# Router tiles and half of the first block's gates beside the output projection, one gate group behind every pair of experts

**Profiler page.** The page is one execution under the profiler, slowest core; times in us unless marked ns, Lnnn a source line. Parts: engine busy times, 40 slices in busy tenths (PEclk is TensorE's granted clock), DMA queues, the critical chain, the costliest instruction groups (busy, mean ns, idle before and its releaser), DMA issues.

```text
span 4114.5 us, 65139 instructions; the slowest of 8 cores (4089.9 to 4114.5 us)
## 1 busy us (share of the span) xinstructions
PE 3103.9 (75%) x19067; PEld 1874.7 (46%) x19368; DVE 2665.6 (65%) x9016; ACT 1287.3 (31%) x2039; POOL 307.2 (7%) x254
## 2 busy tenths in 40 slices
PE   6574578888267706888788878878887787887898
PEld 1132332222045503556456556546555555555665
DVE  0186566777225478887787788777787688688511
ACT  0154437777133303123123123113213213213211
POOL 0143251110011000000000000000000000000000
PEclk9786699999678855999999999999999999999999
DMA  8944679556944210766766766766775775685697
GB/s 224 188 93 72 101 105 139 77 77 82 112 118 139 113 56 35 255 213 208 248 224 203 250 224 205 252 219 201 245 251 174 228 268 176 220 280 183 222 310 274
DMA packets 200473, 747.76 MB, mean 182 GB/s; under 512 B 21433, under 2 KB 23737, under 8 KB 193725
## 3 DMA queue, kind: packets, MB, share of 16 engines
q1 hardware_dynamic: 188370, 657.57, 48.7%
q0 software_dynamic: 6864, 80.22, 15.3%
q10 hardware_dynamic: 4896, 5.77, 0.4%
HBM read 781.18 MB, written 109.63 MB: 217 GB/s over the span
## 4 chain that ended last, share of the span: by engine, by line
PE 44%; DVE 26%; issue 10%; DMA 10%; ACT 5%; POOL 2%; SPq 1%; DVEq 1%; ACTq 0%; POOLq 0%
PE psum L806 13%; PE psum L818 12%; PE psum L786 4%; DVE arena L1520 3%; DVE arena L1519 3%; DMA arena<-sd 2%; PE psum L736 2%; DMA arena<-x 2%; ACT arena L1029 2%; PE psum L661 2%; DVE arena L1493 2%; PE psum L674 2%; DMA arena<-tabu 1%; PE psum L474 1%; DMA x1d<-arena 1%
## 5 line engine op out<-in xcount | busy, mean ns | idle before, releaser
L818 PE MATMUL psum<-arena 128*128 128x512 bf16 x3858 | 969.2, 390 | 209.3 <-DVE arena L1582 129.3
L806 PE MATMUL psum<-arena 128*128 128x256 bf16 x8192 | 1006.1, 277 | 13.1 <-DMA arena<-tabu 12.5
L806 PEld LDWEIGHTS psum<-arena 128*128 128x128 bf16 x8192 | 822.2, 101 | 188.7 <-issue 27.2
L1133 ACT ACTIVATE arena<-psum 128x512 bf16<-128x512 f32 x512 | 305.6, 597 | 1315.9 <-PE psum L806 1292.4
L818 PEld LDWEIGHTS psum<-arena 128*128 128x128 bf16 x4096 | 402.8, 100 | 607.4 <-issue 249.4
L1519 DVE TENSOR_SCALAR arena<-arena 128x128 bf16<-128x128 bf16 x2048 | 504.5, 246 | 208.4 <-PE psum L786 198.7
L1520 DVE TENSOR_SCALAR arena<-arena 128x128 bf16<-128x128 bf16 x2048 | 626.1, 306 | 0.2 <-issue 0.2
L786 PE MATMUL psum<-arena 128*128 128x128 bf16 x2048 | 311.6, 332 | 212.4 <-DVE arena L1520 211.0
L1117 ACT ACTIVATE arena<-psum 128x512 bf16<-128x512 f32 x512 | 287.7, 595 | 493.4 <-PE psum L786 493.2
L1582 DVE TENSOR_TENSOR arena<-arena 128x512 bf16<-128x512 bf16 x512 | 214.3, 419 | 246.0 <-ACT arena L1133 238.2
L786 PEld LDWEIGHTS psum<-arena 128*128 128x128 bf16 x2048 | 220.4, 132 | 310.0 <-issue 270.3
(11 more groups left out here) (219 smaller groups left out, 3071.4 us busy)
## 6 DMA issues: line engine op xcount, KB each, us to landing
arena<-tabu SPq DMA_DIRECT2D x512, 512.0 KB, 4.9
arena<-tabv SPq DMA_DIRECT2D x512, 512.0 KB, 5.0
tabu<-put POOLq DMA_DIRECT2D x16, 2048.0 KB, 24.1
tabv<-pvt POOLq DMA_DIRECT2D x16, 2048.0 KB, 40.4
arena<-w_mod SPq DMA_DIRECT2D x12, 2048.0 KB, 14.1
arena<-x SPq DMA_DIRECT2D x32, 512.0 KB, 4.1
sd<-arena SPq DMA_DIRECT2D x16, 1024.0 KB, 5.1
arena<-sd SPq DMA_DIRECT2D x16, 1024.0 KB, 6.6
```

Of the source, the lines that this page charges most:

```text
L806: ins = pe.matmul(pa[:, j, :], lhsT=k.U[i % NR][:, j, dc, :], rhs=k.h2X[b % 2][:, dc, :], start=dc == 0, stop=dc == 7)
L818: ins = pe.matmul(k.pbank(2 * t + half), lhsT=k.W[i % NR][:, j, t * 128:(t + 1) * 128], rhs=k.V[i % NR][:, j, half * 512:(half + 1) * 512] ...
L1133: act.activation(out=k.gel[i % NR].rearrange("p a t -> p (a t)"), in_=k.pbank(4 + i % 2), func=AF.Gelu).then_inc(k.s("X_gel"), 1)
```

**Old kernel.**

| what | value |
|---|---|
| time, median of 3 | 4111.4 us (4108.44 to 4442.73) |
| profiled execution, its own time | 4116.01 us |
| its span, slowest core | 4114.5 us |
| busy: PE, DVE, ACT, POOL | 75%, 65%, 31%, 7% |
| blocks' output sums (POOL) begin | 1961.38, 2282.66 us |
| a block of Q begins its queries | 1205.31, 1243.14, 1280.90 us |
| stretch 1230 to 1260, in Q | PE busy 23.21, DVE 17.70, ACT 10.86 us |
| stretch 1290 to 1320, in Q | PE busy 19.75, DVE 10.97, ACT 12.12 us |
| gate multiply, L1582, 512 of it | 419 ns each |
| `hidden`, L806 (128x256); `outer`, L818 (128x512) | 277 ns; 390 ns each |
| router and gates of the first block alone | about 1447 to 1631 us |

**Reference program.**

```python
x = x + mod[:, 2] * (concat(ret_lat, diff_lat) @ w_out)
h2 = modulate(x, norm2_g, mod[:, 3], mod[:, 4])
x = x + mod[:, 5] * peer_ffn(h2, w_query, sub_keys, expert_u, expert_v)

def block_fn(hb):                       # PEER_HEADS 8, NKEYS 128, TOPK 16, 16384 experts
    q = (hb @ w_query).reshape(t, PEER_HEADS, 2, PEER_HALF)
    s = jnp.einsum('thpc,hpnc->thpn', q, sub_keys)
    v1, i1 = lax.top_k(s[:, :, 0], PEER_TOPK)
    v2, i2 = lax.top_k(s[:, :, 1], PEER_TOPK)
    cand = (v1[..., :, None] + v2[..., None, :]).reshape(t, PEER_HEADS, PEER_TOPK * PEER_TOPK)
    best, pos = lax.top_k(cand, PEER_TOPK)
    gate = jax.nn.softmax(best, axis=-1)
    act = jax.nn.gelu(jnp.einsum('thkd,td->thk', expert_u[experts], hb))
    return jnp.einsum('thk,thkd->td', gate * act, expert_v[experts])
```

**Patch.**

- The two first router tiles (turns 0 and 1) are done wholly inside Q, and 42 of the 64 gate groups of the first block as well; 22 groups are left behind Q.
- The router runs as one sequence of 16 tiles ("turns"), ahead of the groups by more than a block: three in block 0, two in blocks 1 to 5, one in block 6, at about two steps a pair.
- From block 1 on, one group stands behind every pair; in block 0 there are 32 groups in pairs 16 to 39 and 32 in the rest.
- G is laid out by tile of 128 tokens, so the gate multiply reads it with one more dimension; `outer` waits for the four sums of the block before one by one. Buffers are moved, and loads of expert tables may start when Q's scores are done.

```diff
         S = Alloc(AR, 22 * KBY, 150 * KBY)
-        self.G = [S.get([128, TB], BF16) for _ in range(2)]
+        self.G = [S.get([2, 128, 128], BF16) for _ in range(2)]
...
 RSTEPS = 57
-R_PAIRS = 38
-
-
-def route_steps_at(p):
-
-    n = 2 * RSTEPS
-    return min(n, (p + 1) * n // R_PAIRS) - min(n, p * n // R_PAIRS)
-
-
-def groups_at(p):
-
-    first, last = R_PAIRS, NPAIR - 1
-    upto = lambda q: 0 if q < first else min(NGRP, (q - first + 1) * NGRP // (last - first))
-    return range(upto(p - 1) if p else 0, upto(p))
+NTURN = NT
+TGRP = NGRP // 2
...
+Q_STEPS = {2: 30, 3: 27, 4: 19, 5: 19, 6: 19}
+Q_PLACES = {b: (2, 3, 4, 7, 9, 11, 13, 15) for b in range(3, 7)}
+Q_PLACES[7] = (0, 1, 3, 4, 6, 7, 9, 11, 13, 15)
...
+Q_FIRST = {b: sum(len(Q_PLACES[c]) for c in range(3, b)) for b in range(3, 9)}
...
+def q_groups(b, place):
+
+    if b not in Q_PLACES or place not in Q_PLACES[b]:
+        return ()
+    return (Q_FIRST[b] + Q_PLACES[b].index(place),)
...
+def x_turns(b):
+
+    at = ((2, 0, 14), (3, 17, 20), (4, 40, 21)) if b == 0 else ((2 * b + 3, 1, 28), (2 * b + 4, 33, 28))
+    return [t for t in at if t[0] < NTURN]
...
+def steps_at(b, p):
+
+    n = 0
+    for r, first, pairs in x_turns(b):
+        if first <= p < first + pairs:
+            n += (p - first + 1) * RSTEPS // pairs - (p - first) * RSTEPS // pairs
+    return n
...
+def groups_at(b, p):
+
+    if b + 1 >= NBLK:
+        return range(0)
+    if b > 0:
+        return range(NGRP * (b + 1) + p, NGRP * (b + 1) + p + 1)
+    at = lambda q: 0 if q < 16 else (q - 15) * TGRP // 24 if q < 40 else TGRP + (q - 39) * TGRP // 24
+    return range(NGRP + (at(p - 1) if p else 0), NGRP + at(p))
 
...
@@ -810,11 +881,13 @@
         b, p = i // NPAIR, i % NPAIR
         pe.wait_ge(k.s(f"ld_V{i % NR}"), 16 * (i // NR + 1))
         pe.wait_ge(k.s("X_W"), i + 1)
-        if p == 0 and b >= 1:
-            pe.wait_ge(k.s("X_sum"), 4 * b)
+        if i == 0:
+            pe.wait_ge(k.s("Q_gated"), 2 * NT)
         for j in range(2):
             for t in range(2):
                 for half in range(2):
...
@@ -825,16 +898,16 @@
             hidden(i)
         if i >= 2:
             outer(i - 2)
-        if b + 1 < NBLK:
-            if p == R_PAIRS // 2 + 2:
-                pe_route(pe, k, 2 * b + 2)
-            if p == R_PAIRS + 1:
-                pe_route(pe, k, 2 * b + 3)
-            for g in groups_at(p - 1) if p else ():
-                pe_group(pe, k, NGRP * (b + 1) + g)
-            if p == NPAIR - 1:
-                for g in groups_at(p):
-                    pe_group(pe, k, NGRP * (b + 1) + g)
+        if i < NSTEP:
+            for g in groups_before(i):
+                pe_group(pe, k, g)
+            for r in turned_at(b, p):
+                pe_route(pe, k, r)
+
+
+def groups_before(i):
+
+    return groups_at((i - 1) // NPAIR, (i - 1) % NPAIR) if i else ()
...
@@ -1508,29 +1588,29 @@
 
 def dve_group(v, k, n):
 
-    q = n % NGRP
-    if n % NGRP == 0:
-        v.wait_ge(k.s("R_iT"), 2 * (n // NGRP) + 2)
+    r, q = n // TGRP, n % TGRP
+    if q == 0:
+        v.wait_ge(k.s("R_iT"), r + 1)
     if n >= 2:
         v.wait_ge(k.s("O_mm"), n - 1)
-    iT = k.iT[q // 32]
+    iT = k.iT[r % 2]
     for j in range(4):
-        t = (4 * q + j) % 128
+        t = 4 * q + j
         v.tensor_scalar(out=k.OA[n % 2][:, j, :], in0=k.iotaB, scalar1=iT[:, 0, t:t + 1], scalar2=None, op0=ALU.is_equal)
         ins = v.tensor_scalar(out=k.OB[n % 2][:, j, :], in0=k.iotaB, scalar1=iT[:, 1, t:t + 1], scalar2=iT[:, 2, t:t + 1],
                               op0=ALU.is_equal, op1=ALU.mult)
     ins.then_inc(k.s("O_AB"), 1)
 
 
...
@@ -1542,6 +1622,10 @@
                             in1=k.gate1[:, half * 512:(half + 1) * 512], op=ALU.mult).then_inc(k.s("Q_gated"), 1)
         if j == 0:
             continue
+        b = tt // 2
+        made = range(Q_FIRST[b - 1], Q_FIRST[b]) if b - 1 in Q_PLACES else range(0)
+        for g in made[:Q_EARLY]:
+            dve_group(v, k, g)
         for t in (tt - 1, tt):
             one = slice(t, t + 1)
             v.wait_ge(k.s("Q_rs"), t + 1)
@@ -1550,11 +1634,12 @@
             if t >= 2:
                 v.wait_ge(k.s("Q_tr"), t - 1)
             v.tensor_tensor(out=k.qh[t % 2], in0=k.qtmp[t % 2], in1=k.shift2, op=ALU.add).then_inc(k.s("Q_h2"), 1)
-        if tt >= 7:
-            for _ in range(11):
-                next(first)
-    for _ in first:
-        pass
+        for g in made[Q_EARLY:]:
+            dve_group(v, k, g)
+        for _ in range(Q_STEPS.get(b, 0)):
+            next(steps)
+    for g in range(Q_FIRST[7], NGRP):
+        dve_group(v, k, g)
 
 
...
 def dve_X(v, k, own):
-    for n in range(NGRP):
-        dve_group(v, k, n)
-    steps = iter(())
+    steps = dve_turns(v, k, own, range(2, NTURN))
     for i in range(NSTEP):
         b, p = i // NPAIR, i % NPAIR
         if p == 0:
             v.wait_ge(k.s("O_G"), NGRP * (b + 1))
-            steps = both_tiles(v, k, own, b + 1) if b + 1 < NBLK else iter(())
         v.wait_ge(k.s("X_gel"), i + 1)
         if i >= NR:
             v.wait_ge(k.s("X_out"), i - NR + 1)
-        v.tensor_tensor(out=k.W[i % NR].rearrange("p a t -> p (a t)"), in0=k.gel[i % NR].rearrange("p a t -> p (a t)"),
-                        in1=k.G[b % 2][:, 2 * p:2 * p + 2, :].rearrange("p a t -> p (a t)"), op=ALU.mult).then_inc(k.s("X_W"), 1)
+        v.tensor_tensor(out=k.W[i % NR].rearrange("p a (s t) -> p a s t", s=2), in0=k.gel[i % NR].rearrange("p a (s t) -> p a s t", s=2),
+                        in1=k.G[b % 2][:, :, 2 * p:2 * p + 2, :].rearrange("p s a t -> p a s t"), op=ALU.mult).then_inc(k.s("X_W"), 1)
         if b >= 1 and p == 1:
             dve_sum(v, k, b - 1)
-        for _ in range(route_steps_at(p)):
-            next(steps, None)
-        if b + 1 < NBLK:
-            for g in groups_at(p):
-                dve_group(v, k, NGRP * (b + 1) + g)
+        for _ in range(steps_at(b, p)):
+            next(steps)
+        for g in groups_at(b, p):
+            dve_group(v, k, g)
     dve_sum(v, k, NBLK - 1)
...
```

More of the change, by code:

```diff
@@ L176, in views @@
         self.ess = [S.get([16], F32) for _ in range(2)]; self.ers = [S.get([16], F32) for _ in range(2)]
-        S = Alloc(AR, 90 * KBY, 109 * KBY)
+        S = Alloc(AR, 54 * KBY, 86 * KBY)
         self.ET = [S.get([1024], BF16) for _ in range(NET)]
         self.facc = [S.get([512], F32) for _ in range(2)]; self.fz1 = S.get([512], F32)
-        S = Alloc(AR, 178 * KBY, 200 * KBY)
         self.fy0 = S.get([512], F32); self.fy1 = S.get([512], F32); self.fz0 = S.get([512], F32); self.frz = S.get([512], F32)
+        S = Alloc(AR, 190 * KBY, 206 * KBY)
         self.fr = S.get([512], F32); self.fy = S.get([512], F32); self.fsq = S.get([512], F32); self.fz2 = S.get([512], F32)
         self.frs = S.get([512], F32); self.epsm = S.get([128], F32)
[L186 to L189, removed]
+        self.wqb = Alloc(AR, 86 * KBY, 118 * KBY).get([8, 2048], BF16)
+        self.skT = Alloc(AR, 118 * KBY, 122 * KBY).get([16, 128], BF16)
+        self.wo = Alloc(AR, 122 * KBY, 138 * KBY).get([8, D], BF16)
+        S = Alloc(AR, 138 * KBY, 183 * KBY)
         self.qx = [S.get([D], F32) for _ in range(2)]
         self.qh = [S.get([D], BF16) for _ in range(2)]
-        S = Alloc(AR, 125 * KBY, 174 * KBY)
-        self.qtmp = [S.get([D], F32) for _ in range(2)]
         self.h2T = [S.get([8, TB], BF16) for _ in range(2)]
@@ L196, in views @@
         self.sco = [S.get([2048], F32) for _ in range(2)]
-        S = Alloc(AR, 180 * KBY, 207 * KBY)
+        S = Alloc(AR, 199 * KBY, 207 * KBY)
+        self.qtmp = [S.get([D], F32) for _ in range(2)]
+        S = Alloc(AR, 183 * KBY, 199 * KBY)
         self.SA = S.get([2048], F32)
[L200 to L203, removed]
+        self.v16 = S.get([16, 16], F32); self.ix = S.get([16, 16], U32); self.ixf = self.ix.bitcast(F32)
+        self.best = S.get([8, 16], F32); self.pos = S.get([8, 16], U32); self.pa = S.get([8, 16], U32)
+        self.paf = self.pa.bitcast(F32); self.pbf = self.pos.bitcast(F32)
         self.gexp = S.get([8, 16], F32); self.gsum = S.get([8], F32)
@@ L211, in views @@
         self.h2X = [S.get([8, TB], BF16) for _ in range(2)]
+        self.ot = [S.get([512], F32) for _ in range(2)]
         self.OA = [S.get([4, 128], BF16) for _ in range(2)]; self.OB = [S.get([4, 128], BF16) for _ in range(2)]
         S = Alloc(AR, 22 * KBY, 150 * KBY)
-        self.G = [S.get([128, TB], BF16) for _ in range(2)]
+        self.G = [S.get([2, 128, 128], BF16) for _ in range(2)]
         S = Alloc(AR, 150 * KBY, 180 * KBY)
@@ L266, with gates_at, turned_at @@
 RSTEPS = 57
-R_PAIRS = 38
-def route_steps_at(p):
-    n = 2 * RSTEPS
-    return min(n, (p + 1) * n // R_PAIRS) - min(n, p * n // R_PAIRS)
-def groups_at(p):
-    first, last = R_PAIRS, NPAIR - 1
-    upto = lambda q: 0 if q < first else min(NGRP, (q - first + 1) * NGRP // (last - first))
-    return range(upto(p - 1) if p else 0, upto(p))
+NTURN = NT
```

(137 more changed lines are left out.)

30 lines of the change are left out of this document (16 added, 14 removed).

**Forecast.** From its first expert block on, the kernel was taken as bound by the sum of two engines taking turns, TensorE and VectorE. 4111 - 165 - 59 + 26 - 60 = 3853 us, with coupling 3870, range 3800 to 3970.

**Effect.** New time over old: 0.948, so faster.

The changed kernel takes 0.948 of the time before (95% interval 0.946 to 0.950): its runs took 3889.6 and 3901.9 us, against 4108.4 to 4111.5 us.

The account below looks back on a forecast made before the run.

Parts of the forecast that it names:

- four terms: Whole kernel: blocks 1 to 5 165 us less, block 6 59 less, block 0 26 more, beside the projection 60 less.
- coupling: Whole kernel: a little added to the summed 3853 us, giving the forecast of 3870 us.
- Blocks 1 to 5: 56 pairs at VectorE's 4.4 us, 8 at TensorE's 3.9, 10 us boundary: 288 us a block, 165 less in all.
- 10 us for the boundary: Blocks 1 to 5: 10 us at the boundary, included in the forecast 288 us a block.
- Block 6: Block 6, with one router tile: about 262 us, 59 less.
- Block 0: Block 0, with three router tiles: 3 x 71 + 98 + 27 + 20 of waits is 357 us, 26 more.
- Beside the projection: Ahead of block 0: 42 groups and both tiles go beside the projection, 22 groups stay alone; about 60 us saved.
- The stage's overflow: Beside the projection: VectorE, about half busy in blocks of 37.8 us, overflows by some 80 us.
- The other side: Blocks 1 to 5: 5.4 us in all 64 pairs, 355 us a block, kernel near 4240 us; slower given 0.02.

**Why the prediction was right.**

The forecast was 3870 us, the kernel took 3889.6 and 3901.9; its four terms had the right sign, and each was off by 7 to 21 us. What it lacked was the name of the wait that would go. Some of the nearness is luck: the terms promised 258 us and the profiled spans differ by 226, the 17 us that the forecast added for coupling, with no row behind them, made up half of the gap, and 9 us of the 226 came from a stretch ahead of the projection, where it expected nothing and where the cores of one profile lie 20 us apart.

**The main cause: spreading the gate groups.** The kernel before made all 64 groups of the next block in 26 of a block's 64 pairs, two or three in a pair, with two buffers for the one-hot matrices. VectorE then waited for TensorE's products 28.2 us a block (112.8 us in four blocks), and this wait is gone with one group behind every pair. A pair with two groups took 4.35 us, TensorE's own work; a pair with three took 6.50, since the third was made and multiplied one engine after the other. With nothing but the bunching put back, and with it the router's steps crowded into the first 38 pairs (and, in another stage, the first block's groups moved behind the projection), the wait returned, 28.1 us a block, and a block went from 292 to 319 us, against 321.7 before the change. Bunching alone took the kernel to 4063.5 us, in one run.

**Blocks 1 to 5, predicted 33 us less each, measured 29.7.** The forecast priced a pair by VectorE: 0.42 us for the multiply, 2.5 for two router steps, 1.5 for a group, 4.4 in all, over TensorE's 3.9. It took for granted that the two engines would no longer wait for each other, without naming the wait that would go. The ledger of waits bears it out, and adds one that the sum had not: with one group behind every pair, the multiply waits 22 us a block for gelu or the last copy into G, 16 more than before. Some 19 of the 22 lie in the eight pairs a block without router steps, the last of them at the block's start. Those pairs the sum had, at TensorE's 3.9 us in place of VectorE's 2, together with 10 us for the boundary, so the block came out at 292, near the 288. Dealing the steps out by cost in place of by number did not shorten a block (294 us), so the rest is not a matter of cheap and dear steps.

**The scores, in no term of their own.** The change also loads a tile's scores three pairs ahead in place of one pair too late. That wait cost 14.1 us a block before; put back alone it cost 15.4 us a block, and the kernel took 3978.4 to 4002.1 us, ratio to before 0.968. The forecast had it only inside the difference of 321 and 288: it says nowhere that the scores would come earlier, and without that its 288 would have met a block of 307.

**The wait for the four sums is worth nothing here.** At each change of block TensorE waited 10.6 us for the output sums of the block before, 1.6 after; with the old condition, all four sums at once, put back alone it waited 2.4, and the kernel took 3891.8 us. Before the change VectorE's first router step of a block stood ahead of the sums and waited 8.25 us for scores, so most of it was the scores' wait, seen from another engine.

**The three account for the blocks.** With bunched groups, late scores and the wait for four sums all put back a block took 324.0 us and the kernel 4080. They don't add up (27.2 + 15.4 against 32), since with bunching alone the wait behind gelu is 18 us a block, and 10 with all three.

**Block 6, predicted 59 us less, measured 38.** Mis-sized at both ends: it took 312.6 us before, not the 321 of its neighbours, since no router step, waiting for its scores, stands ahead of its sums at the start of block 7, and 274.4 after in place of 262.

**Block 0, predicted 26 us more, measured 38.** It carries three tiles. The sum of its work was 338 us, and 20 us were given to waits (358 us, written as 357); it took 366.7, and VectorE waited 29 us there for gelu and the last copy into G.

**Beside the projection, predicted 60 us less, measured 67.** Three parts make it up. What stood alone between the last scores product and the first `hidden` was put at 71 + 98 = 169 us and was 187 (1444.9 to 1631.7): it also held a wait of 8.6 us for scores and the turns of two router tiles. The stage's overflow was put at 80 us and was 77 (325 us in place of 248, from GpSimd's first add in step). The 22 groups left behind it took 41 us, not 34: those groups go through one PSUM bank, so product and copy alternate. In the changed kernel, on TensorE and then on ScalarE:

```profile
1525.93 1.01 PE L854 MATMUL psum<-arena 128*128 128x128 bf16 x4 [0.84 <-ACT arena L1207]
1527.78 1.01 PE L854 MATMUL psum<-arena 128*128 128x128 bf16 x4 [0.84 <-ACT arena L1207]
```

```profile
1527.04 0.60 ACT L1207 ACTIVATE arena<-psum 128x512 bf16<-128x512 f32 x1 [1.25 <-PE psum L854]
```

One group takes 1.85 us there; before, VectorE alone set the pace with 1.53 us (105 instructions, 13.1 groups, in 20 us). With the 42 groups moved out of the stage and behind it, the first `hidden` started 32.4 us later: the stage was only 44 us shorter without their 64 us of VectorE's work, so about 20 of these had gone into idle time that the stage had anyway. The rest of the 67 us, 35, came with the router tiles, net of the slower groups, and with whatever the moved buffers and the earlier loads of expert tables did; no run parts these.

**The other side did not come.** The forecast feared that one group behind every pair would put the 5.4 us of the old group stage into all 64 pairs. Those 5.4 us were not the price of one group: they were two or three groups to a pair, 4.35 or 6.50 us, with the wait that the third makes. With one group a pair runs in 3.91 us in the router's cheap steps, and in 4.56 over a whole block.

**What to carry to other kernels.**

Give the engine that feeds another a steady amount in every turn of the loop, no more than there are buffers between them: behind two buffers a turn with two units took the slower engine's own time, one with three 1.5 us more than VectorE's own work of 5.0 (the multiply and three groups). Together they cost 28 us of 322 in waits, though neither engine was full. A third buffer, the other way out, was not tried. Add up an engine's waits over whole periods, before and after: the difference (26 us) told most of what a block would gain (29.7). But follow a wait to its source before counting on it: TensorE's 10.6 us a boundary were mostly the scores' wait seen a second time, and taking the condition they were booked to away brought nothing.

**What the runs showed that was not expected.**

- Waits of one engine don't add up across causes: bunching cost 27.2 us a block, late scores 15.4, both with the four-sum wait 32.
- The same condition on the four sums held TensorE 10.6 us a boundary in one schedule and 2.4 in another, since the engine behind it stood in a wait for a load in the first.
- VectorE's instructions run into each other. One of the gate group's eight lasts 0.25 or 0.31 us in the profile, which would make 2.2 us a group, but they start 0.16 to 0.22 us apart, and a group is done in 1.53 us. The Trainium skill, "VectorE: DVE Perf Modes", section "Two Vector instructions with no wait between them", says that only a held instruction, one whose operands start in another quadrant of partitions than those before, waits until every earlier one has finished; these operands all start at partition 0, and the trace agrees.
